# Hybrid decoder layer on eight cores: two sequences taken in turn, x loaded one stage ahead, up and down weights converted in memory

**Profile.** The page is one execution under the profiler, slowest core; times in us unless marked ns, Lnnn a source line. Parts: engine busy times, 40 slices in busy tenths (PEclk is TensorE's granted clock), DMA queues, the critical chain, the costliest instruction groups (busy, mean ns, idle before and its releaser), DMA issues.

```text
span 2829.7 us, 64678 instructions; the slowest of 8 cores (2790.5 to 2829.7 us)
## 1 busy us (share of the span) xinstructions
PE 2279.8 (81%) x17568; PEld 1400.0 (49%) x17568; DVE 1503.0 (53%) x3184; ACT 1840.0 (65%) x4104; POOL 307.7 (11%) x665
## 2 busy tenths in 40 slices
PE   4476678867889897898878788898889887898696
PEld 2243344445554464544654465546555455545545
DVE  4323334653557645567447734585557643576383
ACT  2365665564767888777555567678767798786252
POOL 1000001310002100012001200020002200021020
PEclk9687798988999999999999999999999999899898
DMA  7622327957424243244444343454325333143442
GB/s 150 184 64 74 75 84 163 198 126 161 142 97 141 97 131 128 66 148 124 123 159 124 116 123 127 132 154 128 129 81 156 104 96 105 58 133 108 145 148 99
DMA packets 120694, 346.72 MB, mean 123 GB/s; under 512 B 11936, under 2 KB 44448, under 8 KB 120352
## 3 DMA queue, kind: packets, MB, share of 16 engines
q1 hardware_dynamic: 114016, 317.55, 35.9%
q0 software_dynamic: 6336, 25.04, 5.9%
HBM read 306.82 MB, written 60.75 MB: 130 GB/s over the span
## 4 chain that ended last, share of the span: by engine, by line
PE 50%; DVE 13%; issue 12%; DMA 11%; ACT 10%; POOL 2%; DVEq 1%; ACTq 1%; SPq 0%; POOLq 0%
PE pb L791 11%; PE pb L801 10%; PE pb L736 4%; PE pb L780 4%; DVE arena L1219 3%; DVE arena L1220 3%; PE pb L629 3%; PE pb L676 3%; DMA b_up<-arena 2%; PE pb L644 2%; DVE arena L1010 2%; PE pb L647 2%; DMA arena<-x 2%; ACT arena L869 2%; PE pb L696 2%
## 5 line engine op out<-in xcount | busy, mean ns | idle before, releaser
L791 PE MATMUL pb<-arena 128*128 128x512 bf16 x2816 | 669.4, 383 | 25.1 <-DVE arena L1220 22.2
L1010 DVE TENSOR_TENSOR arena<-arena 128x512 bf16<-128x512 bf16 (+7 forms) x1274 | 335.8, 282 | 161.2 <-PE pb L647 48.0
L791 PEld LDWEIGHTS pb<-arena 128*128 128x128 bf16 x2816 | 260.2, 98 | 322.7 <-issue 57.3
L975 ACT ACTIVATE arena<-pb,arena 128x512 f32<-128x512 f32 x352 | 274.5, 780 | 202.6 <-POOL arena L1298 190.9
L859 ACT ACTIVATE arena<-pb 128x512 bf16<-128x512 f32 (+3 forms) x640 | 346.5, 542 | 85.4 <-PE pb L660 80.5
L850 ACT ACTIVATE arena<-pb 128x512 f32<-128x512 f32 (+3 forms) x640 | 344.6, 538 | 87.4 <-PE pb L632 52.4
L878 ACT ACTIVATE arena<-pb 128x512 bf16<-128x512 f32 (+3 forms) x640 | 313.5, 537 | 130.2 <-PE pb L696 64.0
L869 ACT ACTIVATE arena<-arena 128x512 bf16<-128x512 f32 (+3 forms) x640 | 369.2, 577 | 32.4 <-DVE arena L1010 29.9
L801 PE MATMUL pb<-arena 128*128 128x256 bf16 x2816 | 340.4, 281 | 44.3 <-POOL arena L1298 22.4
L1219 DVE SCALAR_TENSOR_TENSOR arena<-pb,arena 128x512 f32<-128x512 f32 x352 | 263.7, 749 | 166.6 <-ACT arena L975 164.8
L1298 POOL TENSOR_TENSOR arena<-arena 128x512 bf16<-128x512 f32 x176 | 192.0, 1091 | 1406.5 <-DVE arena L1230 1253.7
(11 more groups left out here) (101 smaller groups left out, 2770.6 us busy)
## 6 DMA issues: line engine op xcount, KB each, us to landing
arena<-b_up SPq DMA_DIRECT2D x154, 512.0 KB, 4.0
arena<-b_dn SPq DMA_DIRECT2D x56, 704.0 KB, 5.4
arena<-x SPq DMA_DIRECT2D x60, 512.0 KB, 6.3
arena<-b_in SPq DMA_DIRECT2D x42, 512.0 KB, 4.7
out<-arena SPq DMA_DIRECT2D x32, 512.0 KB, 3.4
arena<-b_out SPq DMA_DIRECT2D x28, 512.0 KB, 4.9
arena<-w_up POOLq DMA_DIRECT2D x22, 512.0 KB, 8.7
b_up<-arena SPq DMA_DIRECT2D x22, 512.0 KB, 9.8
```

Of the source, the lines that this page charges most:

```text
L791: ins = pe.matmul(p[:], lhsT=wu[:, kc, part * 128:(part + 1) * 128], rhs=hF[:, kc, :], start=(kc == 0), stop=(kc == 7))
L1010: return dve.tensor_tensor(out=out, in0=a, in1=b_, op=op)
```

**Starting point.**

| what | value |
|---|---|
| time, median of 3 runs | 2814.49 us (2811.94 to 2818.22) |
| profiled execution: its own time | 2831.26 us |
| profiled execution: span of the slowest core | 2829.7 us |
| spans of the eight cores | 2790.5 to 2829.7 us |
| mean granted TensorE clock per core | 0.928 to 0.934 |
| busy: TensorE, ScalarE, VectorE, GpSimd | 2279.8, 1840.0, 1503.0, 307.7 us |
| DMA: moved, mean rate | 346.72 MB, 123 GB/s |

**Reference program.**

```python
h = rmsnorm(x, g_mix[l])
p = h @ w_in[l]
q_sb, k_sb, v_sb, c_q, c_kv, k_rope = jnp.split(p, split_at, axis=-1)
o_sb = stick_breaking_attention(q_sb, k_sb, v_sb)          # causal, 8 heads of 64
q = rmsnorm(c_q, g_cq[l]) @ w_uq[l]
kv = rmsnorm(c_kv, g_ckv[l]) @ w_ukv[l]
...                                                         # rotary part of q and k
o_mla = mla_attention(q_nope, q_rope, k_nope, k_rope, v_mla) # causal softmax, 8 heads
o = jnp.concatenate([rmsnorm(o_sb, g_sb_out[l]), rmsnorm(o_mla, g_mla_out[l])], axis=-1)
x = x + o @ w_out[l]
u = rmsnorm(x, g_ffn[l]) @ w_up[l]                          # 1024 -> 2 * 2816
u = causal_depthwise_conv(u, conv_w[l], conv_b[l])          # width 3
gate, val = u[..., :D_FF], u[..., D_FF:]
x = x + (jax.nn.silu(gate) * val) @ w_down[l]
return rmsnorm(x, g_final)
```

**Modification.** The units are renumbered: unit `u` is chunk `u // 2` of sequence `u % 2`, where it was chunk `u % 4` of sequence `u // 4`. The convolution's carried columns are kept per sequence. Of the next unit's four x tiles the first two are loaded at the end of the dense work of the stage before, where they were loaded at the start of the stage. The rotary table of the second sequence is computed in the dense work of the first stage, where it stood beside the softmax attention of that stage. The 22 up slabs and 8 down slabs are converted by GpSimd's queue straight from the float32 input to the bf16 copy in memory, in the first two stages; all their uses, the first too, load the bf16 copy once all conversions of the group have landed. The other weights are handled as before.

```diff
+    def seq_chunk(u):
+        return u % NSEQ, u // NSEQ
...
+    AHEAD = {"up": NJ, "dn": 8}
+    CASTS = [(group, row) for group in ("up", "dn") for row in range(AHEAD[group])]
...
         n, p, d = u + 1, u - 1, u - 2
-        st = [("xload", n, 0), ("xload", n, 1)] + mp[:3] + [("dn", d, 0)] + mp[3:9] + [("dn", d, 1)] + mp[9:15]
+        st = mp[:3] + [("dn", d, 0)] + mp[3:9] + [("dn", d, 1)] + mp[9:15]
...
-               ("htr", p, 2), ("hn", p, 3), ("v", n, 2), ("htr", p, 3), ("v", n, 3), ("vstore", n, 0)]
+               ("htr", p, 2), ("hn", p, 3), ("v", n, 2), ("htr", p, 3), ("v", n, 3), ("vstore", n, 0),
+               ("xload", n + 1, 0), ("xload", n + 1, 1)]
...
-               ("qk", 0, 5), ("krope", 0, 0), ("qk", 0, 6), ("qk", 0, 7), ("kstore", 0, 0)]
+               ("qk", 0, 5), ("krope", 0, 0), ("qk", 0, 6), ("qk", 0, 7), ("kstore", 0, 0), ("xload", 1, 0), ("xload", 1, 1)]
...
     for u in range(NU):
-        ORDER += woven(x_sb(u), y_dense(u))
-        ORDER += woven(x_ml(u), y_up(u - 1) if u >= 1 else [("tab", 0, 1)])
+        dense = y_dense(u)
+        if u == 0:
+            dense.insert(dense.index(("krope", 1, 0)), ("tab", 0, 1))
+        ORDER += woven(x_sb(u), dense)
+        ORDER += woven(x_ml(u), y_up(u - 1) if u >= 1 else [])
...
-        b, T = divmod(u, NT)
+        b, T = seq_chunk(u)
...
-        if (group, row) not in first:
+        if (group, row) not in first and group not in AHEAD:
             first[(group, row)] = n
...
-        hc = arena.take([128, 2 * NJ, 2], F32)
+        hc = [arena.take([128, 2 * NJ, 2], F32) for _ in range(NSEQ)]
...
         def pool_program(pool):
...
+                if (kind == "sa" and (u == 0 and i % 3 == 0 or u == 1 and i % 2 == 0) or kind == "ma" and u == 0 and i % 6 == 0) and ncast < len(CASTS):
+                    if ncast == 0:
+                        is_full(pool, (0, "z", 0))
+                    group, row = CASTS[ncast]
+                    pool.dma_start(out=W16[group][row * 128:(row + 1) * 128, :], in_=W32[group][row * 128:(row + 1) * 128, :]).then_inc(st_ahead[group], 16)
+                    ncast += 1
...
         def sync_program(sp):
...
-                    if first[(group, row)] != nw:
+                    if first.get((group, row)) != nw:
+                        if group in AHEAD and group not in known:
+                            sp.wait_ge(st_ahead[group], 16 * AHEAD[group])
+                            known.add(group)
```

More of the change, by code:

```diff
@@ L226, in x_sb @@
     def x_sb(u):
-        p = SBP[u % NT]
+        p = SBP[seq_chunk(u)[1]]
         out = []
@@ L234, in x_ml @@
     def x_ml(u):
-        p = MLP[u % NT]
+        p = MLP[seq_chunk(u)[1]]
         out = []
@@ L252, in on_scalar @@
         turn = {"mC": u, "qo": u + 1, "otr": u + 1, "qh": u + 1, "htr": u + 1}.get(kind, u - 1)
-        light = turn < 0 or turn >= NU or turn % NT < 2
+        light = turn < 0 or turn >= NU or seq_chunk(turn)[1] < 2
         return kind in ("c", "qe") or light and (kind in ("qn", "qo", "qh") or i % 2 == 0)
@@ L484, in build_program @@
         st_w = [sem("st_w%d" % i) for i in range(WSLOTS)]
+        st_ahead = {group: sem("st_ahead_" + group) for group in AHEAD}
         l_pos = [sem("l_pos%d" % i) for i in range(NSEQ)]
@@ L505, in build_program @@
         for u, what, p in a_list:
-            T = u % NT
+            T = seq_chunk(u)[1]
             if what == "s":
@@ L559, in slot_is_free @@
                 old = slab_src[nw - WSLOTS]
-                if first[old] == nw - WSLOTS:
+                if first.get(old) == nw - WSLOTS:
                     eng.wait_ge(st_w[nw % WSLOTS], 16 * sum(1 for n in first.values() if n % WSLOTS == nw % WSLOTS and n < nw))
@@ L564, in slab_landed @@
             casts = sum(1 for m in first.values() if m % WSLOTS == n % WSLOTS and m <= n)
-            if first[slab_src[n]] == n:
+            if first.get(slab_src[n]) == n:
                 eng.wait_ge(l_c[n % WSLOTS], 16 * casts)
@@ L579, in wait_conv @@
         def wait_conv(eng, u, j, half):
-            b, T = divmod(u, NT)
+            b, T = seq_chunk(u)
             if T:
-                eng.wait_ge((d_cg, d_cv)[half], (b * (NT - 1) + T - 1) * NJ + j + 1)
+                eng.wait_ge((d_cg, d_cv)[half], (u - NSEQ) * NJ + j + 1)
             else:
@@ L1224, in vector_program @@
                         if half == 0:
-                            dve.wait_ge(d_hc, (b * (NT - 1) + T - 1) * NJ + i + 1)
-                        mul(dst[:, 0:2], dst[:, 0:2], hc[:, cj, :], ALU.add).then_inc(done)
+                            dve.wait_ge(d_hc, (u - NSEQ) * NJ + i + 1)
+                        mul(dst[:, 0:2], dst[:, 0:2], hc[b][:, cj, :], ALU.add).then_inc(done)
                 elif kind == "gt" and u < NU - 1:
@@ L1246, in pool_program @@
             done = set()
-            nw = 0
+            nw = ncast = 0
             def weights():
@@ L1252, in weights @@
                     group, row = slab_src[nw]
-                    if first[(group, row)] == nw:
+                    if first.get((group, row)) == nw:
                         slot_is_free(pool, nw)
@@ L1275, in pool_program @@
                             u2, pair2 = divmod(gp - 2, 4)
-                            n2 = len(SBP[u2 % NT]) // 4
+                            n2 = len(SBP[seq_chunk(u2)[1]]) // 4
                             is_full(pool, (u2, "c", (pair2 + 1) * n2 - 2))
@@ L1299, in pool_program @@
                     if T < NT - 1:
-                        pool.tensor_copy(hc[:, 2 * i:2 * i + 2, :], cgv[s][:, :, 512:514]).then_inc(d_hc)
-                        pool.wait_ge(d_hc, (b * (NT - 1) + T) * NJ + i + 1)
+                        pool.tensor_copy(hc[b][:, 2 * i:2 * i + 2, :], cgv[s][:, :, 512:514]).then_inc(d_hc)
+                        pool.wait_ge(d_hc, u * NJ + i + 1)
                     pool.memset(cgv[s][:, :, 512:514], 0.0).then_inc(d_hz)
+                if (kind == "sa" and (u == 0 and i % 3 == 0 or u == 1 and i % 2 == 0) or kind == "ma" and u == 0 and i % 6 == 0) and ncast < len(CASTS):
[4 more added lines that the diff above has]
+                    ncast += 1
                 done.update(ends_of(it))
@@ L1326, in keep @@
                     group, row = slab_src[n]
-                    if first[(group, row)] == n:
+                    if first.get((group, row)) == n:
                         slab_landed(sp, n)
```

**After the run.** New time over old: 1.0049, so close to no change.

The changed kernel takes 2829.78 us (median) against 2817.87 us before, measured side by side: a ratio of 1.0049, 95% interval 1.0032 to 1.0066. It is half a per cent slower, where 2722 us were forecast.

What follows compares the result with a forecast made beforehand. TensorE was taken to set most of a stage's length, about 290 of 330 us. Order -99 us, x and rotary table -8, conversions beside loads +15: about -92 us, 2722 us, between 2685 and 2790.

Steps and rivals of the forecast that it cites:

- the stages follow their chunks: Eight stages after the opening: length goes by the chunk's place T in its sequence, so reordered stages keep their lengths.
- the overlap of the conversions with the other loads: First stage and a half: thirty conversions beside x, key, value and weight loads lengthen those, by estimate 15 us.
- The term of the order: Stages of 327, 367 and 275 us become 237, 303 and 330 us, the others keep their lengths: -99 us.
- x and the rotary table: x loaded earlier and the second rotary table nearly cancel; with a few waits for x gone, -8 us.
- The two stages of first use: Second and third stages: 327 against 303 us, 367 against 330; excess from slot conversions and one late x transfer.
- The rival named: Slow one-after-another memory conversions, 26 us each, hold the up projection back some 250 us, near 2970 us; chance of slower 0.09.

**Why the prediction was wrong.**

The time is 2829.8 us where 2722 was forecast: two nearly equal terms cancel, and the forecast had the second far too small. The change with 28 of its 30 conversions left out gains 60 us, where 107 were forecast, and the conversions in memory take back 72, where 15 were. With one of the two terms put right the sum is 2779 or 2769 us, still inside the stated range of 2685 to 2790 us; the two errors together took the time out of it.

**What held: the stages follow their chunks.** The forecast said that a stage's length goes by the chunk's place T, so that the stages can be put in another order and summed. From the third stage on they take 295, 305, 330, 330, 384 and 364 us after the change, against 303, 330, 379 and 364 for the stages with T = 1, 2, 3 and the last one of the kernel before. The tail takes 232 us in both.

**The step that failed: the overlap of the conversions with the other loads, put at 15 us.** With 28 of the 30 conversions left out, and everything else as changed, the kernel took 2758.2 us. So the conversions cost 72 us, and all of it falls before the third stage, which then begins at 511 instead of 590 us. This is the main cause of the outcome. The prediction gave no sum for its 15 us, and no run shows them. A DMA share of 0.30 in the first stage before the change looks like room for 30 transfers; but that share is an average over a stage in which one short transfer after another (x, a key block, a weight slab) ends a wait. At those moments the engines were full: from 200 to 240 us the conversions held 89.8% of them and the other queue 3.2%. A key load of 128 KB that took 2.2 us before the change landed after 32.87 us, on the chain of waits that leads to the end of the kernel. SyncE, which issues the loads, was held as well: it stood for 29.83 us at one store at the start of the first stage, where it had stood for 1.24 us, and the last x tile of the next chunk was ready for TensorE's work 21 us later, out of the 51 us by which that stage grew. In other runs it stood there for 2.86 us with no conversions in memory, for 13.21 us with two, and for 11.71 us with all 30 spread out. Why it stands is not shown.

**Half of it is bursts.** The place of a conversion in the list does not fix when it is issued: GpSimd has little to wait for and ran ahead, six conversions in 4 us, ten in 5 us. Making it wait for its place gave 2791.5 us, 38 us of the 72. The other 33 us stay when the conversions are spread out; the waits that are then longer than with 28 of them left out are TensorE's for the keys of the softmax attention (32.6 us in total against 16.1) and ScalarE's for x (32.9 against 27.7, both from 110 to 590 us). Cutting their packets from a whole share of a slab to one row changed nothing there (2791.0 us), so this half is not the packets' size. In bursts one-row packets brought the key load down to 13.7 us, but the kernel only to 2812.4 us. What is left goes with the engines' share as such, 0.65 in the first stage against 0.38 with 28 of them left out, but no run lowered that alone, so this part is argued and not shown.

The Trainium skill says on the page "DMA: Bandwidth & Descriptors", section "Queues, rings and completion order", that an engine takes the queues in turn, a whole packet at a time, and that a packet holds several descriptors. The trace agrees: in those 40 us 232 packets of GpSimd's queue passed beside 189 of SyncE's, nearly one for one, and with 17 KB on average against 1 KB such turns leave SyncE's queue only a few per cent of the engines.

**The term of the order was too large as well.** Forecast were -99 us for the stages in their new order, without conversions in the slots, and -8 for x and the rotary table. With the conversions nearly gone it is 2758.2 - 2817.9 = -60 us. The second stage came to 249 us and not 237. The first took 152 us, 9 more than before, with the two remaining conversions issued at its start. And x brought nothing there: ScalarE's wait for x between 110 us and the end of the second stage is 26.7 us, against 27.3 before; with all conversions back in the slots it was 14.9 us and the first stage 139, so the two conversions at the stage's start may have eaten what the early x brings. The lengths were also read from an execution of 2831.3 us, while the median is 2817.9.

**The old way was cheaper than it looked.** The two stages of first use were 24 and 37 us longer than their later likes, the first of them without a down projection, so about 100 us were put down to the slots and a late x. With the conversions returned to the slots and the new order kept, the kernel took 2794.8 us, only 37 us above the run with 28 conversions left out. The slots pace the conversions by themselves: one can't begin before an earlier slab is used and stored, and GpSimd waited 51.2 us for such stores. This cost 26 us in the second stage (275 us against 249) and 19 in the third (320 against 301), while the first was 13 us shorter (139 against 152). So moving the conversions into memory exchanged a cost of 37 us for one of 72.

**The rival named was not what happened.** It was that the conversions go one after another and are slow, so that the up projection waits for them, with break-even at twice 8.7 us each. They took more than that (21.4 us each to land at the median), but up to ten were under way together. The last up slab was issued at 319.8 us and none took over 49.4 us, so all had landed some 119 us before the first up matmul at 488.4. The loads beside them paid. A run whose conversions took the even rows and then the odd ones did show something like it: 22 us or more for each, one after another, and 3285 us.

**What to carry to other kernels.**

A low average DMA share is no room for background transfers where the critical path is made of short loads: look at what the queues do in the very windows where a load ends a wait, and price the loads there. Work put on an engine with little to wait for is issued at once, wherever it stands in the list, so pace it with a wait on the work beside which it should run. Before a staged conversion is moved out, measure what it costs in the new order: here the order, with x and the rotary table moved and the conversions left in the slots, gave 0.85%, and the conversions turned it into a loss of 0.5%.

**What the runs showed of the hardware.**

- With ten conversions outstanding on GpSimd's queue, SyncE's queue got 3.2% of the DMA engines over 40 us, and a 128 KB load took 32.87 us. The queues passed 232 and 189 packets, of 17 KB and 1 KB on average. With packets of one row (4 KB) SyncE's queue got 24.4% in the same stretch and that load took 13.7 us, with the large ones spread out it got 37.9%.
- With six conversions issued between 110.1 and 113.9 us, SyncE stood for 29.83 us, from 110.87 us on, at the issue of one store; it took 1.24 us before the change.
- A transfer whose access has only two steps in its slowest dimension was slow: 22.4 us at the least for 512 KB, where the contiguous one took 5.3 us at the least. GpSimd stood for 22 to 30 us before each next up slab. The Trainium skill, page "DMA: Bandwidth & Descriptors", section "Why a DMA increments its semaphore by 16 and not by 1", says that the number of engines is the largest up to 16 that divides the slowest dimension, which would be two here. The trace agrees: from 200 to 240 us GpSimd's queue held 12.4% of the 16 engines, as two of them do when busy all the time.
- With rows taken 16 apart GpSimd issued six conversions, then stood for 36 us before the next; contiguous ones went out ten in a row.
